# The odd mixer's input turned through HBM and VectorE, not on TensorE

## The diff under test

For stage 2 all four chunks are stored to an HBM scratch tensor as rows of 512 columns, read back so that partition `32 j + a` holds feature groups `j` of every token `32 (4 t + i) + a`, and turned in blocks by one VectorE instruction of 128 partitions a chunk. The stores and reads are issued by SyncE ahead of the loads of mixer pieces 4 to 7, with a wait for the stores between them. The TensorE transposes of chunks 0 to 2 and the VectorE block transposes of chunk 3 are taken out, and the order of the adds, splits and waits in the last two down products and the mixer's first three pieces follows.

```diff
+    X_COLUMNS = x_dram.rearrange("n a t i c -> n i a t c")
+    X_BLOCKS = x_dram.rearrange("n a t i (k j b) -> n j a (t i k) b", k=4, j=4)
...
+        blocks = [work[:, c0:c0 + 1024] for c0 in (0, 1024)]
...
         def turned_bank(s, n, kk):
-            if s in (1, 3) or (s, n) in ((0, 3), (2, 3)):
+            if s == 2:
+                return xT[2 + n % 2][:, kk, :]
+            if s in (1, 3) or (s, n) == (0, 3):
                 return xT[n if s else 0][:, kk, :]
...
+            def fetch_blocks(n):
+                sp.wait_ge(s_xadd, X_READY[2] + n + 1)
+                for i in range(4):
+                    sp.dma_start(X_COLUMNS[n, i], x[32 * i:32 * i + 32, :, 512 * n:512 * n + 512]).then_inc(s_column, 16)
+                sp.wait_ge(s_column, 64 * (n + 1))
+                if n >= 2:
+                    sp.wait_ge(s_turn, 4 * 2 + n - 1)
+                for j in range(4):
+                    sp.dma_start(blocks[n % 2][32 * j:32 * j + 32, :].rearrange("p (m b) -> p m b", b=32),
+                                 X_BLOCKS[n, j]).then_inc(s_blocks[n % 2], 16)
+
             for n, (j, k) in enumerate(MIX1_FIRST):
+                if 4 <= n < 8:
+                    fetch_blocks(n - 4)
                 load(N_MIX1 + n, quad(W_IN1, k, 8) if j == "v" else half(W_IN1, k, 256 * (j // 2) + D * (j % 2)))
...
                 for k in range(16):
-                    if k >= 14 and l == 0:
-                        turned_high(s + 1, k - 14)
+                    if k == 15 and l == 0:
+                        turned_high(2, 0)
...
                     if first == 0 and k == 0:
-                        turned_high(2, 2)
+                        turned_high(2, 1)
                         squares(2, 3)
-                    if first == 0 and k == 2:
-                        turned_high(2, 3)
+                    if first == 0 and k in (2, 3):
+                        turned_high(2, k)
...
+            def turn_within_blocks(n):
+                ve.wait_ge(s_blocks[n % 2], 64 * (n // 2 + 1))
+                ve.transpose(xT[2 + n % 2].rearrange("p k (g a) -> p k g a", a=32),
+                             blocks[n % 2].rearrange("p (g k b) -> p k g b", g=8, k=4)).then_inc(s_turn, 1)
...
                 for k in range(16):
-                    if k >= 14 and l == 0:
-                        turned_low(s + 1, k - 14)
+                    if k == 15 and l == 0:
+                        turn_within_blocks(0)
+                        turned_low(2, 0)
+                        turn_within_blocks(1)
+                        add_to_x(A_FFN[l] + 4 * (NG - 2) + 7, 3, c + k)
+                        turned_low(2, 1)
                     low(c + k + LEAD)
...
                     if first == 0 and k == 0:
-                        turned_low(2, 2)
-                        turn_blocks(2, 3, (0, 1))
                         mean_square(2)
-                        turn_blocks(2, 3, (2, 3))
-                    if first == 0 and k == 2:
-                        turned_low(2, 3)
+                    if first == 0 and k in (2, 3):
+                        turn_within_blocks(k)
+                        turned_low(2, k)
...
                     straight_quad(c + n, n % 2, Y, 4 * frm, True, True, r)
-                    if transposes and n >= 1:
-                        transpose_x(2, n - 1)
...
-                        pe.wait_ge(s_turned, 9 + min(k, 2) if k < 4 else 12)
+                        pe.wait_ge(s_turned, 9 + min(k, 1) if k < 4 else 12)
...
+    x_dram = nc.dram_tensor("x_columns", (4, 32, 2, 4, 512), F32, kind="Internal").ap()
```

More of the change, by code:

```diff
@@ L51, in build @@
           b_spatial, w_pool, pool_scale, w_out_even, w_in_odd, b_forget, w_out_odd, w_up, conv_w,
-          conv_b, w_down, out, c_dram):
+          conv_b, w_down, out, c_dram, x_dram):
     D = x_in.shape[2]
@@ L198, in build @@
         s_turn = sem("x_turned")
+        s_column = sem("x_column_stored")
+        s_blocks = [sem(f"x_blocks_landed{i}") for i in range(2)]
         s_turn_hi = sem("turned_high")
@@ L1163, in ffn @@
                         take_up(l, k // 2, g)
-                    if k >= 8 and not (l == 1 and k >= 12):
+                    if k >= 8 and not (l == 1 and k >= 12) and not (l == 0 and k == 15):
                         add_to_x(A_FFN[l] + 4 * (NG - 2) + k - 8, k % 4, c + k)
@@ L1550, in panel, with down @@
                 turned_panel(c, j, H, r)
-            def down(l, g, c, r=0, frm=0, transposes=False):
+            def down(l, g, c, r=0, frm=0):
                 if frm:
@@ L1605, in ffn @@
                 if l == 0:
-                    down(l, NG - 1, B + 128, frm=1, transposes=True)
+                    down(l, NG - 1, B + 128, frm=1)
                 else:
@@ L1722 @@
                             kind="Internal").ap()
-    build(nc, *args, result, c_dram)
+    x_dram = nc.dram_tensor("x_columns", (4, 32, 2, 4, 512), F32, kind="Internal").ap()
+    build(nc, *args, result, c_dram, x_dram)
     r = run_bass_kernel_spmd(nc, [arrays], core_ids=[0])
```

## The computation

```python
x = x + conv_ffn(rms_norm(x, norm_ffn_g[0]), w_up[0], conv_w[0], conv_b[0], w_down[0])
h = rms_norm(x, norm_mix_g[1])          # odd layer
p = h @ w_in_odd[0]                     # 2048 -> 3 * 2048 + 16
q, k, v = ...                           # 16 heads of 128
log_f = jax.nn.log_sigmoid(p[..., 3 * C_WIDTH:] + b_forget[0])
att = forgetting_attention(q, k, v, log_f)
x = x + att @ w_out_odd[0]
x = x + conv_ffn(rms_norm(x, norm_ffn_g[1]), w_up[1], conv_w[1], conv_b[1], w_down[1])
return rms_norm(x, final_norm_g)
```

## Baseline

| | before |
|---|---|
| median of three runs (lowest, highest) | 2088.09 us (2087.46, 2088.66) |
| span of the profiled execution | 2085.8 us |
| PE busy | 2074.4 us (99%) |
| DVE busy | 1597.1 us (77%) |
| ACT busy | 1051.7 us (50%) |
| share of PE in the chain that ended last | 98% |
| share of the DMA engines by the weights' queue (q1) | 56.3% |
| TensorE transposes of `x` (L1424) | 48, 272 ns each (median) |

### Its profile

How to read it: one execution, slowest core, us unless ns; L and a number is a source line. 1 busy time by engine, 2 the same in 40 slices (tenths; PEclk the granted TensorE clock), 3 DMA queues, 4 the chain that set the end, 5 groups by cost and what they waited for, 6 DMA issues and landing times.

```text
span 2085.8 us, 29718 instructions
## 1 busy us (share of the span) xinstructions
PE 2074.4 (99%) x10916; PEld 1790.7 (86%) x10916; DVE 1597.1 (77%) x2056; ACT 1051.7 (50%) x1095; POOL 26.2 (1%) x57
## 2 busy tenths in 40 slices
PE   9999999999999999999999999999999999999998
PEld 7888888888888888888888888888888888888886
DVE  7988886777677776778788788997776677767677
ACT  7654564445444544456554454465454445444454
POOL 0000000000000000000100000000000000000000
PEclk9999999999999999999999999999999999999999
DMA  8655565555555655655565565556555556556553
GB/s 281 222 168 206 180 210 184 196 195 184 189 193 184 206 182 181 201 186 168 185 214 156 189 209 183 168 188 215 195 184 184 198 182 203 181 182 201 181 195 108
DMA packets 317476, 397.17 MB, mean 190 GB/s; under 512 B 8644, under 2 KB 241132, under 8 KB 317292
## 3 DMA queue, kind: packets, MB, share of 16 engines
q1 hardware_dynamic: 313788, 391.40, 56.3%
q0 software_dynamic: 1056, 3.16, 0.8%
q10 hardware_dynamic: 2576, 1.85, 0.3%
HBM read 394.28 MB, written 2.11 MB: 190 GB/s over the span
## 4 chain that ended last, share of the span: by engine, by line
PE 98%; DVE 1%; ACT 0%; DMA 0%; issue 0%; SPq 0%; DVEq 0%; ACTq 0%
PE ps_turned L1355 37%; PE ps_straight L1394 35%; PE ps_turned L1364 20%; PE ps_straight L1355 1%; PE ps_turned L1394 1%; PE ps_straight L1364 1%; DVE w_low L826 0%; DMA w_raw<-in_w_in_even 0%; PE ps_straight L1624 0%; PE ps_straight L1634 0%; PE ps_turned L1424 0%; PE ps_straight L1532 0%; PE ps_straight L1644 0%; PE ps_turned L1585 0%; PE ps_turned L1581 0%
## 5 line engine op out<-in xcount | busy, mean ns | idle before, releaser
L826 DVE TENSOR_TENSOR w_low<-w_raw,w_high 128x2048 fp32r<-128x2048 f32 x369 | 844.6, 2292 | 330.1 <-ACT w_high L448 297.2
L448 ACT ACTIVATE w_high<-w_raw 128x2048 fp32r<-128x2048 f32 x368 | 704.4, 1918 | 661.4 <-PE ps_straight L1394 282.4
L1355 PE MATMUL ps_turned<-h_split,w_high 128*128 128x512 f32 x3456 | 802.9, 390 | 0.0
L1355 PEld LDWEIGHTS ps_turned<-h_split,w_high 128*128 128x128 f32 x3456 | 643.7, 188 | 130.4
L1364 PEld LDWEIGHTS ps_turned<-h_split,w_low 128*128 128x128 f32 x3456 | 425.4, 192 | 6.2 <-DVE w_low L826 0.2
L1364 PE MATMUL ps_turned<-h_split,w_low 128*128 128x256 f32 x3456 | 429.2, 283 | 0.0
L1394 PE MATMUL ps_straight<-w_high,y_split 128*128 128x512 f32 x1792 | 425.5, 390 | 0.1
L1394 PEld LDWEIGHTS ps_straight<-w_high,y_split 128*128 128x128 f32 x1792 | 335.9, 188 | 70.0 <-issue 0.5
L1394 PE MATMUL ps_straight<-w_low,y_split 128*128 128x512 f32 x896 | 221.3, 389 | 0.0
L1394 PEld LDWEIGHTS ps_straight<-w_low,y_split 128*128 128x128 f32 x896 | 168.2, 188 | 34.9
L1073 DVE SCALAR_TENSOR_TENSOR work<-work,conv_columns 128x256 f32<-128x256 f32 x352 | 154.6, 480 | 11.0
(11 more groups left out here) (191 smaller groups left out, 755.6 us busy)
## 6 DMA issues: line engine op xcount, KB each, us to landing
w_raw<-in_w_up SPq DMA_DIRECT2D x176, 1024.0 KB, 5.0
w_raw<-in_w_down SPq DMA_DIRECT2D x88, 1024.0 KB, 5.0
w_raw<-in_w_in_odd SPq DMA_DIRECT2D x48, 1024.0 KB, 5.3
w_raw<-in_w_in_even SPq DMA_DIRECT2D x23, 1024.0 KB, 6.0
w_raw<-in_w_out_even SPq DMA_DIRECT2D x16, 1024.0 KB, 4.9
w_raw<-in_w_out_odd SPq DMA_DIRECT2D x16, 1024.0 KB, 5.1
work<-c_rows POOLq DMA_DIRECT2D x8, 256.0 KB, 6.5
x<-in_x SPq DMA_DIRECT2D x3, 512.0 KB, 11.8
```

What stands on the lines that cost most here:

```text
L448: a.activation(wh[:, s, :], raw[:, s, :], ACT.Copy).then_inc(s_high, 1)
L826: ve.tensor_tensor(wl[:, s, :], raw[:, s, :], wh[:, s, :].bitcast(F32), ALU.subtract).then_inc(s_low, 1)
L1355: ins = pe.matmul(ps[:, 2 * slot + m, :], hi[:, kk, P * m:P * m + P], acts[:, K, :], start=(K == 0 and not narrow_ran), stop=(K == KC - 1) ...
```

## Forecast, written ahead of the run

TensorE was taken to bound the kernel; at 15 us a chunk plus about 4 us of transposing and splitting, the forget products start 21 us late, the 2.6 us win included, giving 2108 us, range 2094 to 2127 us.

## Timing with the edit

The kernel now needs 0.59% more time.

The changed kernel takes 2100.32 us (median of five runs, 2099.51 to 2101.86) against 2088.09 us before: the ratio is 1.0059 with a 95% interval of 1.0049 to 1.0070, 12.2 us slower. The profiled execution is the one of 2101.86 us. Its span, 2100.2 us, is 14.4 us over that of before, about 1.6 us more than in the median run.

What follows compares the result with a forecast made beforehand.

Steps and rivals of the forecast that it cites:

- 24 transposes of 2.6 us in all: TensorE, 953 to 995 us: transposes taken out in three pieces of 0.87 us; 2.6 us is all the change can win.
- a round trip of `x` through HBM: SyncE's queue before the odd mixer: four stores, a wait until they land and four reads between weight loads, 15 us a chunk.
- 15 us a chunk: SyncE's shared queue: load, stores and reads summed per chunk; chunk 0 lands near 966, then 981, 996 and 1011 us.
- 5.3 for a weight load: Shared queue: a 1 MB weight load, issued just before each chunk's stores, takes 5.3 us.
- 3 for the stores: Shared queue: a chunk's stores, standing behind the weight load, take about 3 us; a 256 KB store takes 2.5 us.
- 6 to 7 for the reads: Shared queue: a chunk's four reads, in runs of 128 bytes, take 6 to 7 us of the sum.
- 21 us late: Forget products, needing all four turned chunks, start near 1015 us instead of 994, the 2.6 us win included.
- Splitting: After the last chunk lands: transposing and splitting add about 4 us before the forget products.
- a chunk's 4,096 runs of 128 bytes at 6 us: Reads of one chunk: estimated 6 us, from the forget weights' 2,048 runs of 64 bytes in 3.0 us.
- VectorE waits for the blocks in order: VectorE in the mixer: waits for each chunk's blocks in order, so the weights behind wait too; no size given.
- the ring of weight buffers: Weight loads in the mixer: the four-deep ring should refill during the stall; no size given.
- The win: TensorE's removed transposes: 2.6 us; alone visible, giving 2085.5 us, if stores and reads overlap loads; faster had chance 0.02.

## Afterwards

### Why the prediction was right, and what in it was not

**Slower, and on the path named.** The prediction said that TensorE bounds the kernel, that 24 transposes of 2.6 us in all were everything to be won, and that a round trip of `x` through HBM would make the odd mixer's first products wait. It gave 2108 us with a range of 2094 to 2127; the kernel took 2100.3 us against 2088.1. TensorE had no gap there before; after the change it has three, 13.0 us together, each ended by VectorE's split of a chunk of `h`.

**The main cause.** The turned chunks come too late, and two limits that end nearly together make them late. The transfers deliver a chunk every 10 to 12 us, where TensorE takes a piece in about 5.5. VectorE, held 7.5 us for chunk 1 and given chunks 2 and 3 behind low halves of weights and behind the row spread (4 us of small transposes that lay out the norm's row factors), reaches chunk 3 only at 1002.7 us, 1.0 us after its blocks landed. That this is nearly the whole loss is shown: with VectorE turning each chunk straight from `x`, so that it waits for no block, and with chunks 2 and 3 earlier in its order, the kernel took 2088.5 us, 11.8 of the 12.2 us back, though every transfer still ran. (It leaves out the exchange between partition groups.) Either alone gives less: without the waits 2095.2 us, with the early order 2099.1 us, the latter within the scatter of the change. TensorE waits for the later of the two, not for their sum.

**The pace of the round trip was mis-sized.** The prediction summed 15 us a chunk, 5.3 for a weight load, 3 for the stores and 6 to 7 for the reads, had the chunks land at 966, 981, 996 and 1011 us, and so had the forget products, which need all four, 21 us late. The chunks landed at 966.9, 978.5, 990.8 and 1001.7 us, and the products came 12.8 us late in the profile (1006.88 against 994.12 us). The parts were about right: chunk 1's four reads took 5.8 us from the first issue to landing (972.71 to 978.5), and its stores 8.0 us with the load ahead of them in the queue (964.68 to 972.7). The step that failed is adding them up: SyncE waits for the stores, not for the reads, so the next load and stores are issued while the reads still run (the next load at 975.59 us, 2.9 us before chunk 1's reads landed), and a chunk costs 10 to 12 us instead of 15. That is read from the rows; no run took a wait of SyncE out. Two terms that the sum left out made up a little of this, VectorE's order and the clock, so that the time came nearer to the predicted 2108 us than the transfers alone would have brought it; that was luck. Splitting was sized well: from the start of chunk 3's turn to the forget products it was 4.2 us against 4 estimated. The Trainium skill, "DMA: Bandwidth & Descriptors", section "Two DMAs through the same engine are not ordered", says that the issuer has to wait for the first DMA's completion before it issues one that reads what the first wrote. The change waits so, and in the trace SyncE stands 3.5 to 5.5 us idle between the issue of a chunk's last store and that of its first read.

**Short runs are a part of the pace, not the cause.** The prediction put a chunk's 4,096 runs of 128 bytes at 6 us, from the forget weights' 2,048 runs of 64 bytes in 3.0 us; with 5.8 us for chunk 1 that held. With the same bytes read in runs of 4 KB the reads of the last two chunks were issued 9.5 and 9.0 us after those of the chunk before, not 12.0 and 10.2, and the kernel took 2098.4 us.

**VectorE's order was underrated.** The prediction said that VectorE waits for the blocks in order and that the weights behind it wait too, and then left that out of the sum. With no block to wait for, VectorE's order alone kept TensorE 7.0 us idle. In the changed kernel itself the last chunk's blocks landed at 1001.7 us and VectorE came at 1002.7, so what ended the wait was its order, 1.0 us behind the transfers that the prediction had named. In the kernel before, chunk 3 was split ahead of the row spread. The prediction was right that the ring of weight buffers would refill in the stall: no wait of ScalarE for a weight piece shows there.

**The clock was not foreseen.** TensorE stood idle in the two long waits, and behind them the granted clock was 0.71 to 0.72 on the mean, part of it at 1.2 GHz; sixteen products took 5.4 to 5.5 us instead of 3.8. The Trainium skill, "TensorE: Matmul & The Clock Gate", section "What's actually happening", has the clock depend on how busy the array was of late. The trace agrees: with spare products run in the waits the granted clock behind them was 1.00 and the same sixteen took 3.9 us. But the kernel took 2099.7 us with them, 0.6 less and within the scatter, for the slower products at chunk 1 were hidden in the next wait.

**The win was swallowed too.** With VectorE's waits and its late order both gone the forget products started 1.3 us earlier than before the change, and the kernel still took 2088.5 us. In the profiled execution a wait of 2.9 us followed, after a weight piece whose load SyncE issued behind the last chunk's reads; that the late piece causes the wait was not tried.

### What to carry to other kernels

When a step leaves the bounding engine for a trip through memory, count how often the trip repeats and compare its pace, issue and landing included, with that of the consumer: trips of 10 to 12 us each cannot feed pieces of 5.5 us when the first chunk is itself only just in time. Add up only those parts that the issuer waits for; here the rest overlapped. Before mending a late input, look at what stands just behind it: here the last transfer and VectorE's order ended 1.0 us apart, and mending either alone won 1 to 5 of 12 us.

### What had not been expected of the hardware

One VectorE transpose of 128 partitions by 1024 elements took 1.25 us, where sixteen of 32 partitions by 256 took 7.2 us for one chunk in the kernel before, in two groups like this one:

```profile
974.87 3.58 DVE L870 STREAM_TRANSPOSE work<-x 32x256 f32<-32x256 f32 x8
```

And issuing is not free: for chunk 2 four stores took SyncE 2.78 us, four reads 2.87 and the load ahead of them 0.85, so that its nine issues fill 6.5 us of its 12. The four reads took 2.84 to 3.82 us over all chunks; with runs of 4 KB the last three chunks' took 1.70 us each.
